# A two-layer diffusion block with mixtures of experts: context slots placed anew, an eighth weight home in layer one, gate blocks released singly in layer two

### Which function is being tuned?

```python
def expert_choice_ffn(h, router_w, router_b, w_gate, w_up, w_down):
    b, n, d = h.shape
    cap = EC_CAPACITY * n // N_EXPERTS            # 64 latent rows, 32 context rows
    affinity = jax.nn.softmax((h @ router_w + router_b).astype(F32), axis=-1)
    gates, idx = lax.top_k(jnp.swapaxes(affinity, 1, 2), cap)
    xg = jax.vmap(lambda hb, ib: hb[ib])(h, idx)
    hid = jax.nn.silu(jnp.einsum('becd,edf->becf', xg, w_gate)) * jnp.einsum('becd,edf->becf', xg, w_up)
    y = jnp.einsum('becf,efd->becd', hid, w_down) * gates[..., None].astype(h.dtype)
    scatter = lambda yb, ib: jnp.zeros((n, d), h.dtype).at[ib.reshape(-1)].add(yb.reshape(-1, d))
    return jax.vmap(scatter)(y, idx)

for l in range(DEPTH):
    ctx_out = l < DEPTH - 1
    ...
    x = x + mod_l[2] * rmsnorm(m_l, norm_mix_post[l])
    f_l = expert_choice_ffn(modulate(rmsnorm(x, norm_ffn_pre[l]), mod_l[3], mod_l[4]), ...)
    x = x + mod_l[5] * rmsnorm(f_l, norm_ffn_post[l])
    if ctx_out:                                   # the same for the context stream
        ...
```

### Which lines change?

Four things. The PSUM jobs of the early context choice get other places in the tail's order of slots. Layer one's cycle of homes has an eighth home (three pieces; its first load waits for the choice). In layer one TensorE turns expert one's context rows and computes the first half of its context gate and up products ahead of expert zero's latent products, and expert zero's down projection now comes behind expert one's gate and up; the order of the loads stays. In layer two a gate block is let go when its own products are done, not together with its up block. The rest is renamed semaphores and buffers that are now single.

```diff
-XRING = [RING + EXTRA] * (DEPTH - 1) + [len(LAST_HOMES)]
+XRING = [RING + EXTRA + 1] * (DEPTH - 1) + [len(LAST_HOMES)]
...
     for c in range(n):
-        order += [("mix", c + 1)] * (c + 1 < n) + [("ctx", 0)] * (early and c == 3) + [("out", c)]
-        order += [("turn", c - 1)] * (c >= 1) + [("ctx", c - 3)] * (early and c > 3)
+        order += [("mix", c + 1)] * (c + 1 < n) + [("ctx", 0), ("ctx", 1)] * (early and c == 4) + [("out", c)]
+        order += [("turn", c - 1)] * (c >= 1) + [("ctx", 2)] * (early and c == 4)
...
         if kind == "up":
             order += [(w, e, b) for b in range(2) for w in range(2)]
-            let_go += [("blocks_used", n)] * 2 + [("gu_lat", e + 1)] * 2
+            if l < DEPTH - 1:
+                let_go += [("blocks_used", n)] * 2 + [("gu_lat", e + 1)] * 2
+            else:
+                let_go += [("gate_used", 2 * e + 1), ("blocks_used", n), ("gate_used", 2 * e + 2), ("gu_lat", e + 1)]
...
+        extra_homes = [((0, 4, extra[i]),) for i in range(EXTRA)]
+        extra_homes += [((0, 2, ar(20480, 2048)), (2, 3, mrows[:, :]), (3, 4, ar(m0 + 3584, 1024)))]
...
-                    elif home == "d":
+                    elif home == "d" or (l < DEPTH - 1 and home == RING + EXTRA):
                         for s in (dve_ph, act_ph):
                             sp.wait_ge(s, PHASES * l + CHOICE_DONE)
...
                 if ctx_on:
                     hidden_ctx(0)
                     hidden_ctx_out(0)
-                    modulated_lat(0)
+                    modulated_ctx(1)
+                modulated_lat(0)
+                if ctx_on:
                     weighted(0)
-                else:
-                    modulated_lat(0)
                 modulated_lat(1)
-                if ctx_on:
-                    modulated_ctx(1)
...
                     gate, up = block(n), block(n + 1)
-                    lat(0, gate, 0)
+                    ins = lat(0, gate, 0)
+                    if not ctx_on:
+                        ins.then_inc(S["gate_used"], 1)
                     ins = lat(0, up, 512)
                     if e == 0:
-                        rows_turned(1)
+                        latent_rows_turned(1)
...
-                    pe.wait_ge(*J.freed(tail("ctx", 2)))
+                    pe.wait_ge(*J.freed(tail("turn", nq - 2)))
+                    context_rows_turned(1)
                     for b in range(2):
                         ins = context_down(0, b, block(4 + b))
                     ins.then_inc(S["down_ctx"], 1)
                 latent_rows_turned(0)
-                n = 0
+                if ctx_on:
+                    pe.wait_ge(S["rows_mod"], n0 + 2)
+                    pe.wait_ge(S["hid_ctx"], n0 + 1)
+                    n = BLOCKS[l].index((0, 1, 0))
+                    context_gate_up(1, 0, block(n), block(n + 1))
                 for e in range(NE):
-                    gate_up(e, n)
-                    n += 4
-                    if ctx_on and e == 0:
-                        pe.wait_ge(S["rows_mod"], n0 + 2)
-                        pe.wait_ge(S["hid_ctx"], n0 + 1)
-                        context_gate_up(1, 0, block(n + 2), block(n + 3))
-                        hidden_turned(0)
-                        down(0, n)
-                        n += 2
-                        rows_turned(2)
-                        continue
-                    if e > 1 or (e and not ctx_on):
-                        down(e - 1, n)
-                        n += 2
+                    gate_up(e, BLOCKS[l].index((0, e, 0)))
+                    if e:
+                        down(e - 1, BLOCKS[l].index((2, e - 1, 0)))
                     hidden_turned(e)
                     if e + 2 < NE:
                         rows_turned(e + 2)
-                down(NE - 1, n)
+                down(NE - 1, BLOCKS[l].index((2, NE - 1, 0)))
```

More of the change, by code:

```diff
@@ L315, in expert_blocks @@
 def expert_blocks(l):
-    stages = [("up", 0)] + [(kind, e - k) for e in range(1, NE) for k, kind in enumerate(("up", "down"))] + [("down", NE - 1)]
+    used = [("up", 0)] + [(kind, e - k) for e in range(1, NE) for k, kind in enumerate(("up", "down"))] + [("down", NE - 1)]
+    loaded = list(used)
     if l < DEPTH - 1:
-        stages.remove(("down", 0))
-        stages.insert(1, ("down", 0))
+        loaded.remove(("down", 0))
+        loaded.insert(1, ("down", 0))
     order, let_go = [], []
-    for n, (kind, e) in enumerate(stages, 1):
+    for kind, e in loaded:
+        n = used.index((kind, e)) + 1
         if kind == "up":
             order += [(w, e, b) for b in range(2) for w in range(2)]
-            let_go += [("blocks_used", n)] * 2 + [("gu_lat", e + 1)] * 2
+            if l < DEPTH - 1:
+                let_go += [("blocks_used", n)] * 2 + [("gu_lat", e + 1)] * 2
+            else:
+                let_go += [("gate_used", 2 * e + 1), ("blocks_used", n), ("gate_used", 2 * e + 2), ("gu_lat", e + 1)]
         else:
@@ L330, in expert_blocks @@
     return order, let_go
-LET_GO_COUNT = {"blocks_used": 2 * NE, "gu_lat": NE, "down_lat": NE}
+LET_GO_COUNT = {"blocks_used": 2 * NE, "gu_lat": NE, "down_lat": NE, "gate_used": 0}
 def expert_turns(l, b):
@@ L442, in build @@
         S = {n: sem(n) for n in [
-            "shifted_ctx", "router_exp_ctx", "aff_ctx", "gates_ctx", "rows_ctx", "aff_turned", "idx_turned",
+            "aff_ctx", "gates_ctx", "rows_ctx", "choice_turned", "gate_used",
             "silu_ready", "mod_rows", "xn_ready", "h_by_dve", "h_by_act", "lam_dots", "lam_exps", "qk_roped", "late_keys0", "late_keys1", "mla_filled", "mla_copied",
@@ L454, in build @@
             "silu_ctx", "silu_lat", "hid_ctx", "hid_lat", "hidT_lat", "hidT_ctx", "rows_mod", "lat_mod", "y_lat", "y_ctx"]}
-        extra_full = [sem(f"extra_full{i}") for i in range(EXTRA)]
+        extra_full = [sem(f"extra_full{i}") for i in range(EXTRA + 1)]
         last_full = {n: sem(f"last_full_{n}") for n in LAST_HOMES if n not in range(RING)}
@@ L576, in build @@
         y_l, got_l, xl, hT_l = ([ar(m0 + 1024 * n + i * 512, 512) for i in range(2)] for n in range(4))
-        sg_l, hid_l = (ar(m0 + 4096 + i * 512, 512) for i in range(2))
+        hid_l = ar(m0 + 4608, 512)
         def expert_banks(l):
             return [J.tile(JOB[l, "lg"] + i) for i in range(NSLOT)]
[L583 to L589, removed]
+        extra_homes = [((0, 4, extra[i]),) for i in range(EXTRA)]
+        extra_homes += [((0, 2, ar(20480, 2048)), (2, 3, mrows[:, :]), (3, 4, ar(m0 + 3584, 1024)))]
         m1 = m0 + 5120
@@ L613, in expert_block @@
             if l < DEPTH - 1:
-                return [(0, 4, extra[b - RING])], extra_full[b - RING], 16 * (l * expert_turns(0, b) + turn)
+                pieces = extra_homes[b - RING]
+                return pieces, extra_full[b - RING], 16 * len(pieces) * (l * expert_turns(0, b) + turn)
             return last_homes[b], last_full[b], 16 * len(last_homes[b]) * turn
@@ L1260, in _, with affinity_exps @@
                 copy_out(rrow, J.tile(jb("rb") + 1)[:, 0:2 * NE], jb("rb") + 1)
-                def affinity_exps(lanes, shifted, signal):
+                def affinity_exps(lanes):
                     e4 = ex.rearrange("p (a g n) -> p a g n", a=2, g=3)[:, :, lanes, :]
-                    act.wait_ge(S[shifted], l + 1)
-                    act.activation(e4, e4, ACT.Exp).then_inc(S[signal], 1)
+                    act.wait_ge(*a.next(S["shifted"]))
+                    act.activation(e4, e4, ACT.Exp).then_inc(S["router_exp"], 1)
                 for i, t in enumerate(q):
@@ L1269, in _ @@
                     if ctx_on and i == 3:
-                        affinity_exps(slice(2, 3), "shifted_ctx", "router_exp_ctx")
+                        affinity_exps(slice(2, 3))
                     j = tail("out", i)
@@ L1279, in _ @@
                 logits_out(nq - 1)
-                affinity_exps(slice(0, 2), "shifted", "router_exp")
+                affinity_exps(slice(0, 2))
                 act.wait_ge(*a.next(S["top_found"]))
@@ L1301, in hidden @@
                         act.wait_ge(S["hid_lat"], n0 + e)
-                    act.activation(gated(l), px[0][:, 0:512], ACT.Silu).then_inc(S["silu_lat"], 1)
+                    act.activation(hid_l, px[0][:, 0:512], ACT.Silu).then_inc(S["silu_lat"], 1)
                 def weighted(e):
@@ L1315, in _ @@
                     act.wait_ge(S["hid_turned"], n0 + e + 1)
-                    act.activation(turned_hidden(l, e), px[2][:, 512:1024], ACT.Copy).then_inc(S["hidT_lat"], 1)
+                    act.activation(hT_l[0], px[2][:, 512:1024], ACT.Copy).then_inc(S["hidT_lat"], 1)
                 weighted(NE - 1)
@@ L1871, in scaled_logits, with affinities @@
                                                     rrow[:, s:s + NE], ALU.mult, ALU.add)
-                def affinities(g, n, shifted, raised, done):
+                def affinities(g, n, done):
```

(24 more changed lines are left out.)

### What did one profiled run look like?

One profiled execution on the slowest core, in us unless ns is written; L12 is line 12 of the kernel. 1 busy time (PEld: TensorE's weight loads), 2 busy tenths in 40 slices (PEclk: granted clock), 3 DMA queues, 4 the chain that ended last, 5 costly groups with the idle time before them and its releaser, 6 DMA issues. The chain is left out here.

```text
span 2186.1 us, 25132 instructions
## 1 busy us (share of the span) xinstructions
PE 1913.0 (88%) x10556; PEld 916.3 (42%) x10556; DVE 633.0 (29%) x1195; ACT 504.2 (23%) x999; POOL 208.6 (10%) x225
## 2 busy tenths in 40 slices
PE   5998999989979999999995999999694978778775
PEld 2656555434423333333333766655342323222221
DVE  2257542352331111111105356523523100000002
ACT  3145541442200000000005145514221100000002
POOL 2300000210011110111111000001100100000000
PEclk9999999989989999999997999999796999888988
DMA  9520305111279999999998123014317999999997
GB/s 350 165 77 1 135 1 180 52 41 76 90 296 400 394 395 399 394 399 395 395 395 307 39 77 135 1 60 172 136 47 292 403 398 406 401 400 406 401 401 268
DMA packets 166976, 534.51 MB, mean 245 GB/s; under 512 B 11208, under 2 KB 19730, under 8 KB 166866
## 3 DMA queue, kind: packets, MB, share of 16 engines
q1 hardware_dynamic: 148720, 487.40, 57.3%
q0 software_dynamic: 16480, 40.21, 6.5%
q10 hardware_dynamic: 1666, 5.31, 0.7%
HBM read 507.72 MB, written 25.17 MB: 244 GB/s over the span
## 5 line engine op out<-in xcount | busy, mean ns | idle before, releaser
L2766 PE MATMUL ps<-ring,arena 128*64 128x512 f32 x1040 | 244.6, 624 | 36.2 <-DMA ring<-in_w_up 33.1
L2766 PE MATMUL ps<-arena 128*64 128x512 f32 x840 | 199.4, 626 | 36.4 <-DMA arena<-in_w_up 36.4
L2105 PE MATMUL ps<-arena,ring 128*128 128x256 f32 (+1 forms) x640 | 202.8, 479 | 5.9 <-DMA ring<-in_w_in 3.0
L2105 PEld LDWEIGHTS ps<-arena,ring 128*128 128x128 f32 x640 | 123.2, 194 | 86.3 <-issue 70.1
L2766 PEld LDWEIGHTS ps<-ring,arena 128*64 128x64 f32 x1040 | 79.5, 143 | 188.5 <-issue 184.8
L2023 DVE TENSOR_TENSOR arena<-arena,ps 128x512 f32<-128x512 f32 x32 | 22.0, 687 | 439.7 <-ACT arena L1302 439.7
L2614 PE MATMUL ps<-ring,arena 128*128 128x512 f32 x320 | 142.8, 601 | 2.2 <-DVE arena L1940 1.8
L789 POOL DMA_INDIRECT expert_sums<-arena,small x32 | 51.6, 1611 | 839.2 <-ACT arena L1309 839.2
L2766 PEld LDWEIGHTS ps<-arena 128*64 128x64 f32 x840 | 64.3, 144 | 160.2 <-issue 160.2
L1302 ACT ACTIVATE arena<-ps 128x512 f32<-128x512 f32 x32 | 19.1, 597 | 453.9 <-PE ps L2766 453.9
L2809 PE MATMUL ps<-ring,arena 128*64 128x512 f32 x496 | 111.3, 594 | 2.8 <-DMA ring<-in_w_down 2.1
(11 more groups left out here) (352 smaller groups left out, 2404.5 us busy)
## 6 DMA issues: line engine op xcount, KB each, us to landing
ring<-in_w_up SPq DMA_DIRECT2D x33, 2048.0 KB, 18.4
ring<-in_w_gate SPq DMA_DIRECT2D x32, 2048.0 KB, 23.3
ring<-in_w_down SPq DMA_DIRECT2D x31, 2048.0 KB, 24.5
ring<-in_ada_w SPq DMA_DIRECT2D x24, 2048.0 KB, 12.9
arena<-in_w_down SPq DMA_DIRECT2D x21, 2048.0 KB, 25.2
arena<-in_w_gate SPq DMA_DIRECT2D x19, 2048.0 KB, 22.7
arena<-in_w_up SPq DMA_DIRECT2D x18, 2048.0 KB, 17.1
ring<-in_w_in SPq DMA_DIRECT2D x6, 2048.0 KB, 15.9
```

The source lines that it names most:

```text
L2105: ins = mm(o[0:n, c0:c1], w[:, k, col:col + n], hT[:, k, c0:c1], start=k == 0, stop=k == KD - 1)
L2766: ins = mm(px[0][hf * 64:hf * 64 + 64, col:col + 512], xl[e % 2][:, at:at + CAP_L], w[c][:, hf * 512:hf * 512 + 512], start=b + c == 0, st ...
```

### How fast was the old version?

| what | value |
|---|---|
| median of three runs | 2183.53 us |
| the profiled execution's own time | 2187.91 us |
| its span | 2186.1 us |
| granted TensorE clock, mean | 0.943 |
| TensorE busy | 1913.0 us (88%) |
| HBM read, written | 507.72 MB, 25.17 MB |
| layer one: choice known (VectorE's mark) | 616.70 us |
| layer one: last expert product ends | 1154.69 us |
| layer one: first step of the residual after the experts | 1172.08 us |
| layer two: last expert product ends | 2161.6 us |
| layer two: first step of the residual after the experts | 2173.15 us |

### What was predicted before the run?

Both expert stages were taken as tied between TensorE and the weight stream, with transfers alone bounding layer two. Terms 2.5 + 0 + 4 + 4.5 = 11 us, taken as 10, gave 2173.5 us, range 2165 to 2183 us.

### Faster or slower?

About level: a run takes 0.39% more time than it did.

The changed kernel takes 2192.76 us (median of seven runs) against 2183.31 us (median of eight) for the kernel before. The ratio is 1.0039, 95% interval 1.0028 to 1.0051, about 8.5 us slower; the plain medians lie 9.4 us apart. The profiled executions have spans of 2191.3 and 2186.1 us; the changed one's own time is 2193.08 us. An eighth execution of the changed kernel took 3409.26 us at a mean granted clock of 0.638 and is left out.

The account below looks back on a forecast made before the run.

Parts of the forecast that it names:

- the mixer's tail: End of the mixer: the third-last output tile no longer waits for a PSUM slot, about 2.5 us saved.
- layer two: Layer two's experts: a gate block released alone lets a load leave about 4.5 us earlier, gaining 4.5 us.
- layer one's expert stage: Gap and experts of layer one: delays paid back by moved products and hidden waits, zero, give or take 3 us.
- the end of layer one: Last product to first residual step: earlier adaLN blocks keep transfers from colliding with last additions and sums' reload, 4 us.
- the delay: Layer one's experts: first latent gate product some 5 us later, first release slipping from 636.1 us to about 641.
- the two homes held 20 us longer: Layer one: expert zero's down projection, now behind expert one's gates, holds two homes 20 us longer.
- this way to a slower kernel: Layer one's transfers never make up the two held homes: up to 15 us, near 2190 us; slower overall 0.07.
- the moved products and two hidden waits: Gap ahead of layer one's experts: moved products (3.6 us) and two hidden waits pay the delays back, zero net.

### Why was the prediction wrong?

The forecast was 2173.5 us, 10 us faster; the kernel came out about 8.5 us slower. Its parts in the mixer's tail and in layer two held. The step that failed is layer one's expert stage, priced at zero: it cost 13.0 us in the traces. A gain of 4 us at the end of layer one did not come either.

**The main cause, first half: the down projection moved behind the next expert's gates.** Of layer one's stage the prediction said "zero, give or take 3 us". It named the delay (first release of a home about 641 us against 636.1; the load that takes it left at 642.2) and the two homes held 20 us longer. It then set only TensorE's own time against them. The transfers did not make up theirs. With both homes held, no load left from 650.8 to 673.6 us, and the rate fell to 274 and 182 GB/s in 660:670 and 670:680 where it had been 404 and 410. From then on the loads came late for TensorE. Behind the turn of expert one's hidden rows it had waited for no block before; now it waited 5.6 us in all, and about 1.9 us more went to slow products behind the first long wait, where the granted clock was 0.50 from 726 to 729 us. When it waits for nothing, TensorE takes 33.28 us from one expert's hidden turn to the next (the kernel before). The ten experts behind expert one took 341.2 us instead of 332.8, with a last wait at 997 us; the waits then stopped. From expert one's hidden turn to the last product it took 486.15 us instead of 477.44. With the projection put back early, that stretch was 477.44 us again and the kernel 8.3 us faster (2186.59 us, ratio 1.0001). With the projection late and nothing else of TensorE's new order it was 486.08 us, and the kernel 9.4 us slower than the one with eight homes and the whole old order (ratios 1.0008 and 0.9965).

The prediction had named this way to a slower kernel, with up to 15 us and an end near 2190 us, and gave all slower outcomes a chance of 0.07. Its own windows, 200 us in which TensorE is busy for 200.00 and the transfers at 1.03, showed that there was little slack to recover in. Idle transfers alone are not the cost, though: with the products in the gap and the projection early they idled too (68 and 18 GB/s in 630:640 and 640:650), and TensorE waited for no block behind the turn of expert one's hidden rows. There TensorE itself had been held up, by 10.4 us in the trace, which fits a cost that comes from loads falling behind TensorE; no run tests this apart.

**Second half: the products moved into the gap wait for the eighth block.** The gap is the time between the choice and the first gathered latent rows; the moved context products read the block of the eighth home, whose load starts only at the choice. The prediction saw the wait (until 631 us, 629.4 measured) and held that the moved products and two hidden waits pay it back. The new order does hide waits: with eight homes, the projection late and no products in the gap, expert one's hidden turn came 56.47 us after the choice, 2.9 us sooner than with eight homes in the old order (59.36) and 4.1 us sooner than before (60.55). The gap took it back and more: 64.81 us in the changed kernel. Both it and the kernel before turned those rows at 677.3 us, but only because its choice came 4.2 us earlier. A gap is only free for work whose data are there: with the projection early, the products in it cost 7.9 us (ratio 1.0001 against 0.9965), and with only the gate half in it, whose block had landed, the cost was gone (0.9968). So the term "zero" was mis-sized by 4.3 us up to expert one's hidden turn, and by 8.7 us behind it.

**The end of layer one: 4 us forecast, none measured.** The mechanism asked that ring homes come free sooner and the next layer's adaLN blocks leave about 10 us earlier. They left at 1135.4 us instead of 1131.6, since the whole weight stream was late. That is 28.1 us ahead of the last expert product instead of 23.1, and it bought nothing: last product to residual step took 17.85 us against 17.39. With eight homes in the old order they left 32.2 us ahead (1123.4 us) and the stretch took 15.1 us; with the gate half alone in the gap and the projection early it was 32.7 us and 14.9 us, and with all the products in the gap and the projection early 30.7 us and 16.1 us. So a gain is seen in the traces of all three kernels with eight homes and the early projection, but it is 1.3 to 2.5 us and not 4.

**The mixer's tail: right in size.** 2.5 us were forecast for a PSUM slot that is free when the third-last tile wants it; the traces show 2.8 us (122.32 to 119.55), the new wait one tile later 0.65 us as against 0.7. By runs, the slots and layer two's single release together gain 6.3 us and the release alone 4.1 us. That leaves about 2.2 us for the slots, but the intervals of these two kernels overlap, so the runs alone don't show it.

**Layer two: right in size.** 4.5 us were forecast for releasing gate blocks singly; alone on the kernel before it gains 4.1 us (ratio 0.9981, 0.9971 to 0.9991). The next load leaves 5.4 us earlier, counted from the choice, and 1680:1700 moves 350 GB/s instead of 243.

**The eighth home is not a cause.** With it and the old order the kernel is the fastest of all, 2177.23 us (0.9965), against 2179.15 us (0.9971) with seven homes and the rest alike; those two can't be told apart by their intervals.

What stays open: the wait for the eighth block was 4.41 us in the changed kernel's trace and 7.96 us in that of the kernel with the early projection, one trace of each. The block landed 16.9 us after the choice in one and 18.9 us in the other. The three loads issued ahead of it had left 9.3 and 8.4 us before the choice, which can account for about 1 us of the 2; the rest was not followed up.

### What carries over to other kernels?

Where one engine never pauses and the transfers are full as well, account for both: a reordering that costs the engine little can still hold buffers, leave the weight queue without a load for 20 us and be paid for over the next ten iterations. Before moving work into a gap, look when its last operand lands, and move only the part whose operands are there. An order change that gives back a buffer later is a change of the transfer schedule; find the load that wants this buffer and everything queued behind it in order.

### What did the runs show of the hardware?

- The transfers held 397 GB/s for 200 us (402 GB/s for 100 us in layer two), and 404 to 411 GB/s in single stretches of 10 us. The Trainium skill, DMA: Bandwidth & Descriptors, section Where 436 GB/s comes from, puts the ceiling of the SBUF ports at 435 GB/s. The trace agrees: no stretch of 10 us or more quoted here lies above it. The same section gives HBM's limit as about 358 GB/s per core, a stack's 716 GB/s divided by its two cores. With the one core of this program loading, the measured 397 GB/s lie above that share, and the measurement decides.
- The gathers of rows, issued by GpSimd, ran beside the weight blocks, issued by SyncE: a gather's rows were used 6.9 us after its issue while weight blocks were in flight (1667.6 to 1674.5 us in the chain of waits of the kernel before). The same page, section Issuing engines are not separate DMA queues, says that transfers of all issuing engines interleave on the same 16 engines; the mean busy share of 1.03 on all of them fits that, though no run here took one stream away.
- Six kernels with the same early part reached layer one's choice between 612.5 and 618.9 us. Most of that spread is there by the tail's start (492.96 us in the first, 498.80 us in the last), ahead of anything changed; differences of a few microseconds should be read between events of one stage, not from the span's start.
- After 7.96 us without a product the granted clock was 0.50 (1.2 GHz), and the 32 context products behind the wait took 6.6 us (634.06 to 640.65 us) instead of 3.64. Behind the 2.19 us wait of the changed kernel the clock was 0.50 from 726 to 729 us and its 32 products took 5.34 us; behind one of 2.31 us, with the projection late and no products in the gap, it stayed at 1.00 and they took 3.64 us.
- The context gate and up products write four groups of 32 partitions of one PSUM tile. All four groups together, 32 products, take 3.64 us at a clock of 1.00; two groups alone, 16 products, take 3.63 us at the same clock. Split in two halves, the work took twice as long.
